# Dividing a 31-tap convolution anew over GpSimd, VectorE and TensorE, and moving its norm and transposes, in a two-block transformer kernel

### Which function is being tuned?

```python
def conformer_conv(u, conv_w, conv_b, ln_g, ln_b):
    h = u[..., :D_CONV] * jax.nn.sigmoid(u[..., D_CONV:])          # glu
    h = lax.conv_general_dilated(h, conv_w[:, None, :], window_strides=(1,),
        padding=[(CONV_WIDTH - 1, 0)], dimension_numbers=("NWC", "WIO", "NWC"),
        feature_group_count=D_CONV) + conv_b                       # 31 taps for each channel
    return jax.nn.silu(layer_norm(h, ln_g, ln_b))

def step(S, inp):                                                  # rwkv7_recurrence
    r_t, w_t, k_t, v_t, kk_t, a_t = inp
    s_kk = jnp.einsum("bhvk,bhk->bhv", S, kk_t)
    S = (S * w_t[:, :, None, :] - s_kk[..., None] * (kk_t * a_t)[:, :, None, :]
         + v_t[..., None] * k_t[:, :, None, :])
    return S, jnp.einsum("bhvk,bhk->bhv", S, r_t)
...
y_conv = conformer_conv(p[..., :2 * D_CONV], ...)
y_rwkv = rwkv7_mix(p[..., 2 * D_CONV:], ...)       # recurrence, norm of each head, bonus, gate
y = jnp.concatenate([y_conv, y_rwkv], axis=-1) @ w_out
x = x + rms_norm(y, g[1])
```

### What does the change do?

The 124 taps are divided anew. TensorE keeps 44 (block 3, and 13 of block 2, 11 groups instead of 16), three of these groups ahead of the levels; VectorE makes 40 (22 of block 1, 18 of block 2), eight ahead of the Gram results and none after level 3; GpSimd makes 40 (block 0, and 9 of block 1), each as a product into a buffer and an addition, with a semaphore after every step. The parts are added after level 3. The transposes of the convolution and the statistics of its norm stand in the inverse's last level, the normed values are transposed back before the scan, and Silu and the rounding of the result run during the scan. In `w_out`, two halves instead of four run before the transposes of the scan's output. The identity that opens each sum of `carry` is multiplied in the rounded type. VectorE takes over two of six copies ahead of the Gram products, and several PSUM banks change.

```diff
-        PE_TAPS = [(c, back) for c in (2, 3) for back in range(31)]
+        PE_TAPS = [(2, back) for back in range(13)] + [(3, back) for back in range(31)]
+        DVE_TAPS = [tap for i in range(18) for tap in ((1, i), (2, 13 + i))] + [(1, i) for i in range(18, 22)]
+        POOL_TAPS = [(0, back) for back in range(31)] + [(1, back) for back in range(22, 31)]
+        CONV_BANK = 4
+        INV_BANKS = ((0, 1, 2), (3, 7, 5))
+        inv_bank = lambda lv, t: CONV_BANK if lv == 4 and t else INV_BANKS[t][1]
...
-                    pool.wait_ge(S.conv_ready, 1)
-                    pool.wait_ge(S.conv_evac, 1)
+                    pool.wait_ge(S.glu_ready, 1)
+                    weight = lambda c, back: pc("conv_w", (30 - back) * 4 + c).broadcast_to([P, T - back])
+                    src = lambda c, back: glu[:, c * T:(c + 1) * T - back]
+                    tt(conv[:, 0:T], src(0, 0), weight(0, 0), ALU.mult).then_inc(S.tap_step, 1)
+                    tt(tap_pool[:, 22:T], src(1, 22), weight(1, 22), ALU.mult)
+                    pool.wait_ge(S.tap_step, 1)
+                    tt(conv[:, 0:T], conv[:, 0:T], pc("conv_b", 0).broadcast_to([P, T]), ALU.add).then_inc(S.tap_step, 1)
+                    taps = [tap for tap in POOL_TAPS if tap not in ((0, 0), (1, 22))]
+                    for i, (c, back) in enumerate(taps):
+                        late = (tap_pool if c else conv[:, 0:T])[:, back:T]
+                        tt(tap_own[:, 0:T - back], src(c, back), weight(c, back), ALU.mult).then_inc(S.tap_step, 1)
+                        pool.wait_ge(S.tap_step, 2 * i + 3)
+                        last = tt(late, late, tap_own[:, 0:T - back], ALU.add)
+                        if i + 1 < len(taps):
+                            last.then_inc(S.tap_step, 1)
+                            pool.wait_ge(S.tap_step, 2 * i + 4)
+                    last.then_inc(S.conv_ready, 1)
+                    pool.wait_ge(S.yf_ready, 1)
...
+            def conv_taps(k):
+                if k >= len(TAP_GROUPS):
+                    return
+                if k == 0:
+                    pe.wait_ge(S.glu_ready, 1)
+                    pe.wait_ge(S.at_ready, 1)
+                pe.wait_ge(S.diag_ready, k + 1)
+                for i, (c, back) in enumerate(TAP_GROUPS[k]):
+                    last = mm(PS[:, CONV_BANK, (c - 2) * T + back:(c - 1) * T], diag[k % 2][:, i, :],
+                              glu[:, c * T:(c + 1) * T - back], start=back == 0, stop=back == (12 if c == 2 else 30))
+                last.then_inc(S.conv_mm, 1)
             for t in range(TT):
                 if t:
+                    conv_taps(0)
                     pe.wait_ge(S.gram_ready, 1)
                 gram(0, At, Bt, t)
                 gram(0, Bt, At, t, 256)
                 gram(2, Kt, At, t)
                 gram(2, Kt, Rt, t, 256)
                 gram(6, Bt, Rt, t).then_inc(S.gram_done, 1)
+            conv_taps(1)
+            conv_taps(2)
             pe.wait_ge(S.gram_ready, 2)
...
             for lv in range(5):
+                if lv == 4:
+                    pe.wait_ge(S.conv_ready, 2)
+                    pe.wait_ge(S.conv_evac, 1)
+                    for t in range(TT):
+                        for c in range(4):
+                            last = nc.tensor.transpose(PS[:, 6 + t, c * P:(c + 1) * P],
+                                                       conv[:, c * T + t * P:c * T + (t + 1) * P], ident)
+                    last.then_inc(S.convT_done, 1)
                 for t in range(TT):
-                    conv_taps(4 * lv + t)
+                    conv_taps(3 * lv + 3 + t)
                     pe.wait_ge(S.inv_ready, 2 * lv + t + 1)
-                    blockmul(3 * t, Loffs[t], XiTs[t], t).then_inc(S.invq_done, 1)
+                    blockmul(INV_BANKS[t][0], Loffs[t], XiTs[t], t).then_inc(S.invq_done, 1)
...
+                conv_taps(3 * lv + 5)
                 for t in range(TT):
-                    conv_taps(4 * lv + 2 + t)
                     pe.wait_ge(S.invq_ready, 2 * lv + t + 1)
-                    last = blockmul(3 * t + 1, Xis[t], Qis[t], t)
+                    last = blockmul(inv_bank(lv, t), Xis[t], Qis[t], t)
                     if lv < 4:
-                        last = blockmul(3 * t + 2, Qis[t], Xis[t], t)
+                        last = blockmul(INV_BANKS[t][2], Qis[t], Xis[t], t)
                     last.then_inc(S.invx_done, 1)
...
+            pe.wait_ge(S.cn_ready, 2)
+            for c in range(4):
+                for t in range(TT):
+                    at = c % 2 * T + t * P
+                    last = nc.tensor.transpose(PS[:, 6 + c // 2, at:at + P], tmp[:, t * 512 + c * P:t * 512 + (c + 1) * P],
+                                               ident)
+            last.then_inc(S.cnT_done, 1)
...
-                    mm(PS[:, bank, cs], ident, ident, start=True, stop=False)
+                    mm(PS[:, bank, cs], ident_r, ident_r, start=True, stop=False)
...
-            for t in range(TT):
-                state_kv(t)
+            state_kv(0)
+            pe.wait_ge(S.rounded_ready, 1)
             pe.wait_ge(S.u_ready, 1)
...
             pe.wait_ge(S.xa_ready, 1)
-            pe.wait_ge(S.conv_evac, 1)
-            carry(1, 7)
+            carry(1, 2)
             state_bu(1)
+            pe.wait_ge(S.convY_ready, 4)
+            state_kv(1)
             pe.wait_ge(S.u_ready, 2)
             state_bu(2)
             pe.wait_ge(S.xa_ready, 2)
             carry(2, 0)
+            pe.wait_ge(S.gt_ready, 1)
...
-            pe.wait_ge(S.conv_ready, 1)
-            pe.wait_ge(S.conv_evac, 1)
-            for t in range(TT):
-                for c in range(4):
-                    last = nc.tensor.transpose(PS[:, 4 + t, c * P:(c + 1) * P],
-                                               conv[:, c * T + t * P:c * T + (t + 1) * P], ident)
-            last.then_inc(S.convT_done, 1)
             pe.wait_ge(S.yc_ready, 4)
-            pe.wait_ge(S.cn_ready, 2)
-            for c in range(4):
-                for t in range(TT):
-                    at = c % 2 * T + t * P
-                    last = nc.tensor.transpose(PS[:, 6 + c // 2, at:at + P], tmp[:, t * 512 + c * P:t * 512 + (c + 1) * P],
-                                               ident)
-            last.then_inc(S.cnT_done, 1)
             def mixed_rows(js):
                 for j in js:
                     pe.wait_ge(S.yf_ready, [1, 1, 1, 1, 2, 2, 3, 3][j])
                     rows_half(2 * FIRST["w_out"] + j, h_hi[:, j, :], h_lo[:, j, :], 0, j == 0, False)
-            mixed_rows(range(4))
+            mixed_rows(range(2))
             pe.wait_ge(S.yn_ready, 2)
             for c in range(4):
                 for t in range(TT):
...
                 if c % 2:
                     last.then_inc(S.ynT_done, 1)
-            mixed_rows(range(4, 6))
+            mixed_rows(range(2, 6))
...
-                A(dst[:, t, :], PS[:, bank, :], ACT.Copy).then_inc(S.tok_ready, 1)
+                if i not in (1, 3):
+                    A(dst[:, t, :], PS[:, bank, :], ACT.Copy).then_inc(S.tok_ready, 1)
...
-            diagonals(0)
-            diagonals(1)
+            for k in range(5):
+                diagonals(k)
             for lv in range(5):
+                if lv == 3:
+                    act.wait_ge(S.conv_mm, len(TAP_GROUPS))
+                    for c in (2, 3):
+                        last = A(conv[:, c * T:(c + 1) * T], PS[:, CONV_BANK, (c - 2) * T:(c - 1) * T], ACT.Identity,
+                                 bias=pc("conv_b", c))
+                    last.then_inc(S.conv_evac, 1)
                 for t in range(TT):
                     act.wait_ge(S.invq_done, 2 * lv + t + 1)
                     A(Qis[t], PS[:, 3 * t, :], ACT.Copy).then_inc(S.invq_ready, 1)
                     if t and lv < TT:
                         act.wait_ge(S.ru_done, lv + 1)
                         A(RU0[:, lv, :], PS[:, 6, :], ACT.Copy).then_inc(S.ru_ready, 1)
-                    for k in ((4 * lv + 2,), (4 * lv + 3, 4 * lv + 4, 4 * lv + 5))[t]:
-                        diagonals(k)
-            act.wait_ge(S.conv_mm, len(TAP_GROUPS))
-            for c in (2, 3):
-                last = A(conv[:, c * T:(c + 1) * T], PS[:, 7, (c - 2) * T:(c - 1) * T], ACT.Identity, bias=pc("conv_b", c))
-            last.then_inc(S.conv_evac, 1)
+                for k in range(3 * lv + 5, 3 * lv + 8):
+                    diagonals(k)
+            act.wait_ge(S.cvar_step, 1)
+            A(cstd, cvar, ACT.Sqrt).then_inc(S.cvar_step, 1)
             for t in range(TT):
                 act.wait_ge(S.u_done, t + 1)
                 A(U0[:, t, :], PS[:, t, :], ACT.Copy).then_inc(S.u_ready, 1)
+            act.wait_ge(S.cnT_done, 1)
+            for c in range(4):
+                A(CY[:, c, :], PS[:, 6 + c // 2, c % 2 * T:(c % 2 + 1) * T], ACT.Silu, bias=pc("ln_b", c),
+                  scale=pc("ln_g", c)).then_inc(S.convY_ready, 1)
```

(112 more changed lines are left out.)

### Where does the old version spend its time?

How to read it: one execution, slowest core, us unless ns; L and a number is a source line. 1 busy time by engine, 2 the same in 40 slices (tenths; PEclk the granted TensorE clock), 3 DMA queues, 4 the chain that set the end, 5 groups by cost and what they waited for, 6 DMA issues and landing times.

```text
span 1735.0 us, 25948 instructions
## 1 busy us (share of the span) xinstructions
PE 1619.4 (93%) x10244; PEld 1398.9 (81%) x10244; DVE 1126.4 (65%) x1417; ACT 850.0 (49%) x1280; POOL 63.0 (4%) x73
## 2 busy tenths in 40 slices
PE   6879868989999899999689999999999999999999
PEld 6768748868888788878478888888889987788887
DVE  4845565457666766674957666766667955666665
ACT  6434135555444644454355444544457656554443
POOL 0200000000000000000300000000000004200000
PEclk9889979999999999999899999999999999999999
DMA  6320024424555455545214555455553552245553
GB/s 249 124 96 2 2 73 158 170 104 151 198 189 194 145 185 179 196 168 194 89 62 169 191 193 180 161 192 194 183 180 134 184 193 73 74 170 184 199 176 120
DMA packets 37075, 263.59 MB, mean 152 GB/s; under 512 B 4224, under 2 KB 4352, under 8 KB 5760
## 3 DMA queue, kind: packets, MB, share of 16 engines
q1 hardware_dynamic: 35712, 257.97, 42.4%
q0 software_dynamic: 704, 2.62, 0.4%
q10 hardware_dynamic: 576, 1.84, 0.3%
HBM read 261.36 MB, written 1.05 MB: 151 GB/s over the span
## 4 chain that ended last, share of the span: by engine, by line
PE 87%; DVE 8%; ACT 4%; issue 1%; DMA 1%; SPq 0%; DVEq 0%; ACTq 0%
PE PS L483 21%; PE PS L413 14%; PE PS L414 13%; PE PS L415 13%; PE PS L484 11%; PE PS L487 3%; PE PS L652 2%; PE PS L675 2%; PE PS L486 2%; PE PS L407 1%; DVE w_lo L1466 1%; PE PS L537 1%; DMA raw_weights<-W 1%; PE PS L561 1%; DVE arena L1718 1%
## 5 line engine op out<-in xcount | busy, mean ns | idle before, releaser
L1466 DVE TENSOR_TENSOR w_lo<-raw_weights,w_hi 128x1024 fp32r<-128x1024 f32 x488 | 592.7, 1233 | 388.6 <-ACT w_hi L1024 383.4
L1024 ACT ACTIVATE w_hi<-raw_weights 128x1024 fp32r<-128x1024 f32 x488 | 511.4, 1059 | 389.7 <-PE PS L415 196.3
L483 PE MATMUL PS<-h_both,w_hi 128*128 128x512 f32 x1540 | 555.3, 399 | 0.3 <-DVE h_both L1492 0.3
L484 PE MATMUL PS<-h_both,w_lo 128*128 128x256 f32 x1540 | 433.0, 281 | 0.0
L483 PEld LDWEIGHTS PS<-h_both,w_hi 128*128 128x128 f32 x1540 | 291.0, 189 | 64.2 <-issue 1.6
L484 PEld LDWEIGHTS PS<-h_both,w_lo 128*128 128x128 f32 x1540 | 292.1, 190 | 9.2
L413 PE MATMUL PS<-h_both,w_hi 128*128 128x256 f32 x560 | 163.6, 292 | 15.7 <-DVE h_both L1492 8.7
L413 PE MATMUL PS<-w_hi,g_hi 128*128 128x512 f32 x440 | 171.5, 390 | 0.0
L415 PE MATMUL PS<-w_hi,g_lo 128*128 128x512 f32 x440 | 171.2, 389 | 0.0
L414 PE MATMUL PS<-w_lo,g_hi 128*128 128x512 f32 x440 | 171.2, 389 | 0.0
L413 PE MATMUL PS<-w_hi,h_both 128*128 128x512 f32 x352 | 142.7, 405 | 25.0 <-DVE w_lo L1466 13.6
(11 more groups left out here) (350 smaller groups left out, 1883.3 us busy)
## 6 DMA issues: line engine op xcount, KB each, us to landing
raw_weights<-W SPq DMA_DIRECT2D x244, 1024.0 KB, 4.8
post_gain<-post_gains POOLq DMA_DIRECT2D x3, 512.0 KB, 3.9
x_resid<-x SPq DMA_DIRECT2D x2, 512.0 KB, 7.1
arena<-mem POOLq DMA_DIRECT2D x1, 1024.0 KB, 5.4
out<-x_resid SPq DMA_DIRECT2D x2, 512.0 KB, 2.6
ptab<-cols ACTq DMA_DIRECT2D x1, 857.0 KB, 9.1
ctab<-consts ACTq DMA_DIRECT2D x1, 758.0 KB, 6.0
rtab<-rows ACTq DMA_DIRECT2D x1, 176.0 KB, 11.5
```

The costliest lines, as they stand in the source:

```text
L483: mm(both_out, hi, h_both[:, :, c, :], start=c == 0, stop=False)
L484: mm(PS[:, bank + j, 0:T], lo, h_hi[:, c, :], start=False, stop=False)
L1024: A(w_hi[:, n % H, :], raw[:, n % (2 * R), :], ACT.Copy).then_inc(S.hi_ready, 1)
L1466: v.tensor_tensor(w_lo[:, n % H, :], raw[:, n % (2 * R), :], w_hi[:, n % H, :].bitcast(F32), ALU.subtract).then_inc(S.lo_ready, 1)
```

### How fast was the old version?

| | us |
|---|---|
| device time, median of 3 | 1734.88 |
| profiled execution, its own time | 1736.75 |
| its span | 1735.0 |
| TensorE busy | 1619.4 (93% of the span) |
| VectorE busy | 1126.4 (65%) |
| ScalarE busy | 850.0 (49%) |
| GpSimd busy | 63.0 (4%) |
| chain that ended last, by engine | PE 87%, DVE 8%, ACT 4% |

### What did the forecast say?

The prediction took TensorE (93% busy) to bound the kernel, except for its waits in this stage. It summed 1734.9 - 18.8 - 2 + 0 = 1714 and predicted 1714.5 us, range 1708 to 1723.

### Did it help?

The edit saved 1.0% of the run time.

The changed kernel took 1717.31 us (median of 4, 1716.97 to 1717.42) against 1734.67 us: 17.4 us less, a ratio of 0.9899 with a 95% interval of 0.9887 to 0.991. The profiled execution has a span of 1715.4 us; that of the kernel before has one of 1735.0 us and took 1736.75 us, 2 us above its median, so the two traces differ by some 2 us more than the medians.

What follows compares the result with a forecast made beforehand.

Steps and rivals of the forecast that it cites:

- The stretch behind the scan: Between scan and w_out: TensorE's waits of 5.40, 5.16, 4.37 us and transposes of 1.97, 1.94 us go, 18.8 us.
- 2 us of slow clock: At w_out's start: an estimated 2 us more saved, since its first product at 0.80 us shows a slow clock after waits.
- let everything ahead cancel: Ahead of the scan: savings of some 9 and about 2 us against 3.9 us of transposes and 7 us of waits.
- Count nothing back: In w_out: two halves instead of four should still nearly cover the norm of the scan's output, so 0 us.
- 7 us of new ones: In the inverse: estimated TensorE waits behind additions after VectorE taps, late diagonal groups, and last-level joining and statistics, 7 us.
- GpSimd as the way to lose: GpSimd taps over 2.6 us would delay the join to near 207 us, giving about 1741 us; chance of slower 0.03.

### Why was the prediction right in its total and wrong in two of its terms?

**The main cause.** The new division of the 124 taps brings most of the gain. With the division alone, the norm still behind the scan and four halves of w_out ahead of the last transposes, the kernel took 1724.74 us, 10.7 us under the kernel before, where the whole change brought 17.4 us and, measured again, 15.9. Some 1.3 us of the 10.7 are carry's cheaper identity, which stayed in. The division works mainly at the end of the chain: before, VectorE still had taps to make when the scan was over and TensorE waited 5.40 us for them; with the division that wait is gone, and the time from the scan's end to the first product of w_out fell from 18.84 to 10.50 us. Two halves of w_out instead of four ahead of the transposes of the scan's output bring 3.9 to 5.4 us more: with four put back the kernel took 1722.85 us, 12.0 us under the kernel before, and TensorE waited 3.62 us for VectorE.

**The stretch behind the scan: right in size, credited to the wrong part.** The forecast was that 18.8 us of waits and transposes go, with 2 us of slow clock. The stretch went from 18.84 to 0.81 us. But the forecast gave nearly all of the gain to emptying the stretch and let everything ahead cancel. The move of the norm takes 9.7 us out of the stretch, yet in the traces it lengthened the inverse by 4.4 us and the scan by 5.5 us. What it is worth in all is small and not well known. With the norm put back behind the scan and two halves kept ahead of the transposes, the median was 1720.96 us, 2.0 to 3.5 us less gain than with it moved, but three of seven executions took some 1729 us, and the ratio over all seven puts the gain at 9.7 us, 6 to 8 us less. With four halves on both sides the move brought 1.3 us by the medians and nothing by the ratios.

**"Count nothing back" in w_out: too careful.** From its first product to that of the next matrix TensorE took 30.40 us, before 37.42: 7.0 us less, where the forecast had 2 us of clock. The wait of 3.63 us behind the transposes went as well, as the halves that now follow them cover VectorE's work.

**Ahead of the scan things did not cancel.** This is the step that failed. In the traces the finished inverse came 1.75 us later after the stage's start (89.89 against 88.14 us) and the scan took 4.15 us longer (30.47 against 26.32): 5.9 us lost, where 0 was forecast.

The larger part is the clock of TensorE, for which the forecast had no term. Of the scan 13.7 us ran at half clock (1.2 GHz instead of 2.4) although TensorE was busy throughout, against some 3 us before, which is about 5 us of time. With TensorE's earlier pauses filled by products that nobody reads, one traced execution had the scan at the full clock and 6.0 us shorter. The other two changes of the scan were small and nearly cancelled: 1.0 us of transposes moved in, and the identity gave 1.3 us where about 2 were forecast.

The smaller part is the waits in the inverse. The forecast put 7 us of new ones against some 9 us of taps taken from TensorE, less 2 us for the transposes moved in. The waits in the levels came to 15.9 us, but the kernel before had 4.0 us of them, and its waits ahead of the levels shrank, so that TensorE's idle time up to the finished inverse rose by 8.3 us (22.8 against 14.4) while its busy time fell by 6.6 us. Part of these waits came from a cost that the forecast had not: a tap of VectorE, 0.45 us before the change (1.79 us for four), took 0.74 us beside a working GpSimd. With 38 of GpSimd's taps left out the longest wait went from 4.21 to 0.93 us, TensorE's idle time to 16.6 us, and the time to 1710.42 us, 24.4 us under the kernel before. By the times and the traces 5.6 to 8.5 us lie in this. The other 10.6 us of waits stayed as they were without GpSimd's taps: two of 1.86 us for ScalarE's diagonal matrices, and 2.9 and 3.9 us in the last two levels, where TensorE has no group of taps left to cover VectorE.

The Trainium skill has the reason for the slower taps in "GPSIMD Engine Reference", Key points: GpSimd shares its SBUF interfaces with VectorE, with contention for VectorE instructions that have two SBUF inputs or use a 2-port mode. The traces agree: taps with two SBUF inputs went from 0.44 to 0.74 us, while an addition with an operand from PSUM stayed at 0.69 us. Scalings, which have one tensor as input, went from 1.14 to 2.61 us for four; that they ran in such a mode would fit, and no run here shows the mode.

**GpSimd as the way to lose: rightly set aside.** Its 40 taps were forecast to end at 163 us and ended at 164.5, some 19 us ahead of the join. Its own length cost nothing; what it did to VectorE did. For taps of 2.6 us the forecast named about 1741 us; its own sum, 1714 us and 29 us of waiting, gives 1743.

**The sum.** From the first transposes of the stage to the next matrix the traces give +1.75 us up to the finished inverse, +4.15 in the scan, -18.03 behind it and -7.02 in w_out, which is -19.2 us. The stage began 1.3 us later and the rest of the kernel was 1.8 us shorter: -19.6 us, the whole difference of the two traced executions (1715.4 and 1735.0 us). The medians differ by 17.4 us, as the traced execution of the kernel before was 2 us slower than its median. Against the traces the forecast gave 4.3 us too little credit behind the scan (20.8 for 25.1) and left out 5.9 us of debit ahead of it. That these nearly cancelled, and the total came within 3 us, is luck.

### What carries over to other kernels?

Before work is moved out of a gap, ask what it will cost where it lands: here a chain of 10.5 us behind the scan came back almost in full inside the inverse and the scan, and the runs put the gain of moving it at 1.3 to 3.5 us by the medians, with a spread as large as that. Work handed to an idle GpSimd is free for GpSimd but not for VectorE: price the long runs of VectorE instructions that read two SBUF operands, and the fast single-input ones, at their slowed duration for as long as GpSimd runs (0.74 instead of 0.44 us, 0.65 instead of 0.29 us). When products that filled the pauses of a dependent chain are taken away, the pauses come back: of 6.6 us less work on TensorE nothing was left at the end of the inverse. Keep just enough independent products ahead of a dependent chain to cover it, and leave the rest for behind the transposes, where the next chain needs covering.

### What did the runs show of the hardware that was not expected?

- GpSimd is slowed in turn by VectorE: a product of 244 columns took 0.92 us and the addition 1.03 us while VectorE worked on two SBUF inputs, against 0.59 and 0.62 us for 245 columns a moment before, when VectorE read from PSUM.
- Which of the two pays differs from case to case. A product of VectorE with two SBUF inputs took 0.68 us beside GpSimd, as without it, and GpSimd's product beside it took 1.06 us; beside VectorE's taps, which were slowed to 0.74 us, GpSimd's products took about 0.6 us.

```profile
139.54 0.68 DVE L1806 TENSOR_TENSOR silu_gate<-arena,ctab 128x512 f32<-128x512 f32 x1
```

```profile
139.60 1.06 POOL L336 TENSOR_TENSOR arena<-arena,ptab 128x234 f32<-128x234 f32 x1
```

- The clock of TensorE fell to half during stretches in which it was busy without a break, at 201 us in the changed kernel, after pauses of 2.88 and 3.94 us that ended 25 and 17 us earlier; the stretch lasted 13.7 us in one execution and 10.3 us in another. In both kernels with the norm late, whose inverse had pauses of 2.89 us and 1.5 us at the end, only about 3.4 us of it lay in the scan.
- The same kernel gave 1717.31 us in one series and 1719.52 us in another, each with about 1 us of spread or less. The mean granted clock does not explain this: it was 0.977 in all executions of the first and 0.976 to 0.978 in three of the four of the second, and the cause stays open. The kernel with the norm late and two halves gave 1718.89 to 1720.96 us in four of its executions and 1727.6 to 1729.8 us in the other three. There the mean clock was lower in the longer ones (0.967 to 0.969 against 0.973 to 0.976), so more half clock goes with them; where it fell was not traced.
